# Expert outputs added to x in memory by indirect transfers, routing work spread over expert steps, and an opening that waits bank by bank

## The edit

Outputs. Each expert's output rows are multiplied by their slot's routing weight as they leave PSUM, and an indirect transfer adds them to `x2_dram`, a copy of x in memory that is stored once the first residual is done; slots without a token add to 128 spare rows. The weight of each slot comes from eight small matmuls of the one-hot selection with the weights in three fp16 parts. At the end `xs` is loaded from `x2_dram`; `y_back`, `diag_w` and the row numbers are gone. Empty slots of a gather have an index beyond the bound and bring nothing.

Routing. Expert weights, overflow counts and the last expert's selection come after the second expert's split or in later expert steps; the gated product of the first expert comes before that split.

Opening. The ada product writes 32 rows for each of its four row groups, so two copies take the place of four; the first weight piece is split before the modulation; the first chunk waits for banks of tokens one by one; three matmuls on `ident` are gone there; `spg_b` is loaded later.

```diff
-        y_dram = nc.dram_tensor("y_dram", [(E - 1) * P, D], F32).ap()
+        x2_dram = nc.dram_tensor("x2_dram", [SEQ + P, D], F32).ap()
 ...
# SyncE
                     for t in range(T):
+                        sp.dma_start(x2_dram[t * P:(t + 1) * P, :], xs[:, t, :]).then_inc(s_x1_out, 16)
+                    for t in range(T):
                         sp.wait_ge(s_h2b, H2_DONE[t])
                         sp.dma_start(h2_dram[t * P:(t + 1) * P, :], h2_tok[t][:]).then_inc(s_h2st, 16)
 ...
-            for e in range(12, E - 1):
-                keep_y(e, e % 2, 2 * e + 2)
-            sp.wait_ge(piece_used, moe_piece(E - 1, 3) + 1)
+            sp.wait_ge(piece_used, moe_piece(E - 3, 11) + 1)
             sp.dma_start(fin_b[:], final_g.rearrange("(a d) -> a d", a=1).broadcast_to([P, D])).then_inc(fin_in, 16)
+            sp.wait_ge(y_added[0], 16 * (E // 2))
+            sp.wait_ge(y_added[1], 16 * (E // 2 - 1))
+            for t in range(T):
+                sp.dma_start(xs[:, t, :], x2_dram[t * P:(t + 1) * P, :]).then_inc(s_back[t], 16)
# GpSimd
+            def add_outputs(parity):
+                pool.indirect_dma_start(x2_dram, bass.IndirectOffsetOnAxis(ap=place_v[:, parity, 1:2], axis=0),
+                                        y_rows[:, parity, :], None, bounds_check=SEQ + P - 1,
+                                        compute_op=ALU.add).then_inc(y_added[parity], 16)
+            def fetch_tokens(i, h, fetch=True, add=True, earlier=True):
+                if fetch:
+                    pool.wait_ge(s_xrTh, i * 4 + (2 * h + 4))
+                    pool.wait_ge(gathered[h], i * 16 + (16 + 16 * h))
+                pool.wait_ge(pool_step, i * 2 + (3 + h) + 1)
+                if add:
+                    pool.wait_ge(s_yev, i * 4 + 2 * h)
+                    if earlier:
+                        pool.wait_ge(y_added[h], i * 16)
+                take(i * 2 + (4 + h), h)
+                if fetch:
+                    gather((1 + h) % 2)
+                if add:
+                    add_outputs((1 + h) % 2)
 ...
-            for t in range(T):
-                for c in range(2):
-                    pool.indirect_dma_start(y_back[:, t, c, :], None, y_dram,
-                                            bass.IndirectOffsetOnAxis(ap=row_of[:, 4 * c + t:4 * c + t + 1], axis=0))\
-                        .then_inc(s_back[t], 16)
# ScalarE, opening
-            for j in (2, 3):
-                r = slice(32 * j, 32 * j + 1)
-                nc.scalar.activation(ada0[r, :], bank[r, 7, :], ACT.Copy).then_inc(s_ada_row, 1)
+            nc.scalar.activation(ada0[64:P, :], bank[64:P, 7, :], ACT.Copy).then_inc(s_ada_row, 1)
+            high1(0)
 ...
-                    high1(k // 2)
+                    high1(k // 2 + 1)
# VectorE
                 for half in range(2):
                     cols = slice(half * BANK, (half + 1) * BANK)
-                    v.tensor_tensor(y_rows[:, parity, cols], bank[:, 6 + half, :], g2_b[:, cols], ALU.mult).then_inc(s_yev, 1)
+                    v.scalar_tensor_tensor(out=y_rows[:, parity, cols], in0=bank[:, 6 + half, :], scalar=weight,
+                                           in1=g2_b[:, cols], op0=ALU.mult, op1=ALU.mult).then_inc(s_yev, 1)
 ...
+            low(moe_piece(0, 0), moe_piece(0, 0) + 1)
             for n in range(2):
                 weights_of_choice(n)
             normalise()
+            gated_act(0, 1, FIRST_MOE_PIECE + 8)
+            turned_low(3)
+            for n in (2, 4):
+                low(moe_piece(0, n), moe_piece(0, n) + 1)
+            dve.wait_ge(s_h2st, 16 * T)
             weights_of_experts()
-            rows_of_places()
-            low(moe_piece(0, 0), moe_piece(0, 0) + 1)
-            for n in range(2):
-                rows_of_choice(n)
-            overflows_of_any()
-            overflows_of_experts()
-            turned_low(3)
-            gated_act(0, 1, FIRST_MOE_PIECE + 8)
-            for n in (2, 4):
-                low(moe_piece(0, n), moe_piece(0, n) + 1)
-            last_picks()
-            dve.wait_ge(s_h2st, 16 * T)
-            dve_step_of(0, 0, keep=False)
-            dve_step_of(0, 1, stored=False)
-            dve_step_of(1, 0, stored=False)
+            parts_of_weights()
+            dve_step_of(0, 0, keep=False, after_turn=weights_of_slots)
+            dve_step_of(0, 1, stored=False)
+            overflows_of_any()
+            overflows_of_experts()
+            dve_step_of(1, 0, stored=False)
+            last_picks()
             dve_step_of(1, 1)
 ...
-            def add_back(t):
-                dve.wait_ge(s_back[t], 32)
-                v.scalar_tensor_tensor(out=xs[:, t, :], in0=y_back[:, t, 1, :], scalar=w_tok[:, T + t:T + t + 1],
-                                       in1=xs[:, t, :], op0=ALU.mult, op1=ALU.add).then_inc(s_t1, 1)
             def add_spread(t):
-                dve.wait_ge(s_t1, t + 1)
+                dve.wait_ge(s_back[t], 16)
                 dve.wait_ge(s_last, t + 1)
# TensorE
                 for q in range(4):
                     p = 4 * n + q
-                    if n == 0:
-                        pe.wait_ge(s_hT, max(2 * q + 2, 4))
+                    if n == 0 and q != 1:
+                        pe.wait_ge(s_hT, 2 * q + 2)
                     pe.wait_ge(lo_pool, p + 1)
                     for b in range(4):
+                        if n == 0 and q == 0 and b > 1:
+                            pe.wait_ge(s_hT, b + 1)
 ...
-            pe.wait_ge(s_hT, 1)
-            keep_clock_up(0, 3)
             chunk(0, 0, True)
 ...
-            keep_clock_up(1, 3)
+            for _ in range(3):
+                mm(bank[:, 1, :], ident[:], g2_b[:, 0:BANK], start=True, stop=True)
 ...
             for t in range(T):
                 for half in range(2):
-                    mm(bank[:, 2 * t + half, :], last_spread[:, t, :], y_rows[:, 1, half * BANK:(half + 1) * BANK],
-                       start=True, stop=False)
-                pe.wait_ge(s_back[t], 32)
-                for half in range(2):
-                    m = mm(bank[:, 2 * t + half, :], diag_w[:, t, :], y_back[:, t, 0, half * BANK:(half + 1) * BANK],
-                           start=False, stop=True)
+                    m = mm(bank[:, 2 * t + half, :], last_spread[:, t, :], y_rows[:, 1, half * BANK:(half + 1) * BANK],
+                           start=True, stop=True)
```

More of the change, by code:

```diff
@@ L143, in trunk_kernel @@
     w_tok = keep_late("w_tok", 2 * T, F32)
-    row_of = keep_late("row_of", 2 * T, I32)
-    tok_of = keep_late("tok_of", E, I32)
-    tok_now = keep_late("tok_now", 2, I32)
+    AHEAD = 4
+    places = keep_late("places", 2 * (E + AHEAD), I32)
+    place_now = keep_late("place_now", 2 * 2, I32)
+    slot_w = keep_late("slot_w", E, F32)
     slot_iota = keep_late("slot_iota", P, F32)
@@ L155, in trunk_kernel @@
     head_ones4 = at("head_ones4", A_AT + 2 * KB, [P, P], F32)
-    fin_b = at("fin_b", RING_AT + 8 * KB, [P, D], F32)
-    y_back = at("y_back", RING_AT + 16 * KB, [P, T, 2, D], F32)
+    fin_b = at("fin_b", RING_AT + 16 * KB, [P, D], F32)
     out_sb = at("out_sb", RING_AT + 48 * KB, [P, T, D], F32)
@@ L174, in trunk_kernel @@
     last_spread = at("last_spread", HT_AT + 14 * KB, [P, T, P], F32)
-    diag_w = at("diag_w", HT_AT + 12 * KB, [P, T, P], F32)
+    w_part = at("w_part", HT_AT + 14 * KB, [P, 3, T * E], F16)
+    w_val = at("w_val", HT_AT + 15 * KB, [P, 2, 3, T * E], F16)
     o = [CONST_AT]
@@ L249, in trunk_kernel @@
             "mask_ready", "rank_done", "onehot_ready", "tokens_found", "tok_of_ready", "routing_done"))
+        s_x1_out, s_wval, s_wsum, s_places, s_slotw, s_wnow = map(sem, (
+            "x1_stored", "weight_parts_ready", "slot_weights_summed", "places_ready", "slot_weights_ready",
+            "slot_weight_taken"))
         gathered = [sem("tokens_gathered0"), sem("tokens_gathered1")]
@@ L255, in trunk_kernel @@
             "overflow_weights_in", "overflow_tokens_in", "overflow_pe", "overflow_dve", "overflow_silu"))
-        y_stored = [sem("outputs_stored0"), sem("outputs_stored1")]
-        s_back = [sem(f"outputs_back{t}") for t in range(T)]
+        y_added = [sem("outputs_added0"), sem("outputs_added1")]
+        s_back = [sem(f"x2_back{t}") for t in range(T)]
         s_pick, s_pickT, s_spread = map(sem, ("last_pick_ready", "last_pick_turned", "last_spread_ready"))
-        s_diag_w, s_last = sem("diag_w_ready"), sem("outputs_spread")
-        s_t1, s_t2, s_sq3, s_t3, s_r3, s_t4, out_st = map(sem, (
-            "y2_added", "x2_ready", "x2_squares", "x2_rms", "x2_r_ready", "out_ready", "out_stored"))
+        s_last = sem("outputs_spread")
+        s_t2, s_sq3, s_t3, s_r3, s_t4, out_st = map(sem, (
+            "x2_ready", "x2_squares", "x2_rms", "x2_r_ready", "out_ready", "out_stored"))
         def rt(n):
@@ L275, in k_bank @@
             return (k + 4) % 8
-        row_f, over_f, place_f = routing[:, 23, 0:2 * T], routing[:, 24, :], routing[:, 25, 0:2 * T]
```

(106 more changed lines are left out.)

25 lines of the change are left out of this document (10 added, 15 removed).

## The computation

```python
for l in range(DEPTH):                                   # DEPTH = 1, SEQ = 512, D_MODEL = 1024
    ada = c_act @ w_ada[l] + b_ada[l]
    sh1, sc1, g1, sh2, sc2, g2 = jnp.split(ada, N_ADA, axis=-1)
    h = modulate(rms_norm(x, norm1_g[l]), sh1, sc1)
    proj = h @ w_in[l]                                   # 1024 x 2560
    ...                                                  # gated conv | spatial gating, norm: y
    x = x + g1[:, None, :] * (y @ w_out[l])
    h2 = modulate(rms_norm(x, norm2_g[l]), sh2, sc2)
    x = x + g2[:, None, :] * moe(h2, router_w, router_b, exp_w_gate[l], exp_w_up[l], exp_w_down[l])
return rms_norm(x, final_g)

def moe(...):                                            # 16 experts, top 2 of one group of 4
    combine = grouped_router(hf, router_w, router_b)
    for e in range(N_EXPERTS):
        act = jax.nn.silu(hf @ w_gate[e]) * (hf @ w_up[e])      # D_EXPERT = 512
        out = out + combine[:, e:e + 1] * (act @ w_down[e])
```

## The kernel as it stood

| what | value |
|---|---|
| median of 3 runs | 555.9 us (554.79 to 556.77) |
| profiled execution, its own time | 557.93 us |
| profiled execution, its span | 556.0 us |
| PE busy (matmuls) | 516.4 us, 93% |
| DVE busy | 448.3 us, 81% |
| ACT busy | 304.3 us, 55% |
| POOL busy | 126.5 us, 23% |
| 260 to 300 us: PE, DVE busy | 40.00, 39.45 us |
| 300 to 400 us: PE, DVE busy; DMA | 100.00, 95.07 us; share 1.01, 409 GB/s |
| 530 to 540 us: PE, DVE busy; DMA | 6.71, 4.63 us; share 1.00, 355 GB/s |
| chain that ended last | PE 81%, DVE 9%, DMA 5% |

### One profiled run, no edit

The page is one execution under the profiler, slowest core; times in us unless marked ns, Lnnn a source line. Parts: engine busy times, 40 slices in busy tenths (PEclk is TensorE's granted clock), DMA queues, the critical chain, the costliest instruction groups (busy, mean ns, idle before and its releaser), DMA issues.

```text
span 556.0 us, 6960 instructions
## 1 busy us (share of the span) xinstructions
PE 516.4 (93%) x2434; PEld 407.5 (73%) x2435; DVE 448.3 (81%) x479; ACT 304.3 (55%) x385; POOL 126.5 (23%) x83
## 2 busy tenths in 40 slices
PE   1689999999989999987999999999999999999974
PEld 0168888877867886765888888888888888888731
DVE  1138997866965628999999999999999999999647
ACT  3148404234051209255877778777787778777413
POOL 0018971177430213030111011101111011000140
PEclk9999999999989999997999999999999999999998
DMA  8999827749972423286999999999999999991193
GB/s 326 410 394 416 327 77 286 299 182 377 401 268 79 155 77 114 114 295 222 347 386 426 401 406 409 408 426 406 408 422 418 420 415 414 418 351 41 39 335 156
DMA packets 36842, 170.59 MB, mean 307 GB/s; under 512 B 4346, under 2 KB 5442, under 8 KB 21972
## 3 DMA queue, kind: packets, MB, share of 16 engines
q1 hardware_dynamic: 30096, 153.15, 69.8%
q0 software_dynamic: 3312, 12.06, 5.8%
q10 hardware_dynamic: 3412, 5.08, 2.6%
HBM read 158.20 MB, written 12.08 MB: 306 GB/s over the span
## 4 chain that ended last, share of the span: by engine, by line
PE 81%; DVE 9%; DMA 5%; ACT 1%; issue 1%; SPq 1%; POOL 1%; DVEq 0%; POOLq 0%
PE bank L1398 24%; PE bank L1400 24%; PE bank L1399 24%; DMA ring<-in_w_ada 4%; PE bank L1565 2%; DVE ring_lo L1101 2%; DMA y_back<-y_dram,row_of 2%; PE bank L1591 1%; DVE h_tok L973 1%; PE bank L1539 1%; PE bank L1361 1%; PE bank L1444 1%; DVE out_sb L1300 1%; PE bank L1338 1%; PE bank L1496 1%
## 5 line engine op out<-in xcount | busy, mean ns | idle before, releaser
L607 ACT ACTIVATE w_hi<-ring 128x1024 fp32r<-128x1024 f32 x220 | 218.9, 1058 | 46.4 <-DVE hT_lo L944 15.5
L1101 DVE TENSOR_TENSOR ring_lo<-ring,w_hi 128x2048 fp32r<-128x2048 f32 x96 | 215.4, 2284 | 11.6 <-ACT w_hi L607 11.5
L1398 PE MATMUL bank<-w_hi,xT_hi 128*128 128x512 f32 x256 | 102.2, 399 | 6.7 <-DVE xT_lo L1106 5.5
L502 POOL TENSOR_TENSOR ring_lo<-ring,w_hi 128x1024 fp32r<-128x1024 f32 x28 | 80.3, 2895 | 89.7 <-ACT w_hi L607 89.7
L1400 PE MATMUL bank<-ring_lo,xT_hi 128*128 128x512 f32 x256 | 100.4, 392 | 0.0
L1399 PE MATMUL bank<-w_hi,xT_lo 128*128 128x512 f32 x256 | 100.3, 392 | 0.0
L1398 PEld LDWEIGHTS bank<-w_hi,xT_hi 128*128 128x128 f32 x256 | 48.6, 190 | 17.0 <-DVE xT_lo L1106 6.0
L507 POOL COPY tok_now<-tok_of 128x1 int32 (+1 forms) x15 | 12.5, 838 | 204.3 <-PE bank L1565 182.1
L1400 PEld LDWEIGHTS bank<-ring_lo,xT_hi 128*128 128x128 f32 x256 | 48.5, 189 | 10.5
L1399 PEld LDWEIGHTS bank<-w_hi,xT_lo 128*128 128x128 f32 x256 | 48.6, 190 | 9.5
L1398 PE MATMUL bank<-w_hi,hT_hi 128*128 128x512 f32 x128 | 50.8, 397 | 2.2 <-DVE hT_lo L932 2.1
(11 more groups left out here) (241 smaller groups left out, 655.0 us busy)
## 6 DMA issues: line engine op xcount, KB each, us to landing
ring<-in_exp_w_gate SPq DMA_DIRECT2D x32, 1024.0 KB, 8.3
ring<-in_exp_w_up SPq DMA_DIRECT2D x32, 1024.0 KB, 7.7
ring<-in_exp_w_down SPq DMA_DIRECT2D x32, 1024.0 KB, 8.4
ring<-in_w_ada SPq DMA_DIRECT2D x24, 1024.0 KB, 14.6
ring<-in_w_in SPq DMA_DIRECT2D x10, 1024.0 KB, 18.5
y_dram<-y_rows SPq DMA_DIRECT2D x15, 512.0 KB, 9.2
ring<-in_w_out SPq DMA_DIRECT2D x4, 1024.0 KB, 8.6
xs<-in_x ACTq DMA_DIRECT2D x4, 512.0 KB, 7.4
```

What stands on the lines that cost most here:

```text
L502: nc.gpsimd.tensor_tensor(low_of_piece(p), raw_of(p), w_hi[:, p % SLOTS, :].bitcast(F32), ALU.subtract).then_inc(lo_pool, 1)
L607: nc.scalar.activation(w_hi[:, p % SLOTS, :], raw_of(p), ACT.Copy).then_inc(hi_ready, 1)
L1101: v.tensor_tensor(ring_lo[u][:], ring[:, u, :], w_hi[:, p % SLOTS:p % SLOTS + 2, :].bitcast(F32) .rearrange("p a n -> p (a n)"), ALU.subtr ...
L1398: mm(out_ap, a_hi, b_hi, start=first, stop=False)
```

## On the chip

The edit saved 2.5% of the run time.

| what | before | after |
|---|---|---|
| median | 556.32 us (4 runs, 554.79 to 556.77) | 542.44 us (4 runs, 540.21 to 542.60) |
| ratio, 95% interval | 1 | 0.9746 (0.9714 to 0.9778) |
| profiled execution, span | 556.0 us | 540.6 us |
| profiled execution, its own time | 557.93 us | 542.46 us |

A forecast was written before the change was run, and what follows sets the result against it. The prediction took TensorE, busy for 93% of the span, as the bound. From 555.9 us it took 3 (opening), 4 (routing) and 6 (end), giving 542.9; it said 543.5 us as some may stay in transfers, range 538 to 551.

The forecast's parts named there:

- The bound: Whole kernel: TensorE is busy 93% of the span, so the change pays only where TensorE or the end waits.
- Opening: Before the first projection: starting on two banks with the first weight piece split gives 2.7 us, fewer ada copies 0.6; counted 3.
- Routing: Second expert's start: 5.5 us xT_lo wait and 1.6 us of slow matmuls shrink; about 2 us wait stays; counted 4 us.
- End: Final output tiles: 2 MB read instead of 4, one 1.28 us VectorE pass less per tile; counted 6 us.
- The reserve of 1 us: Kernel end: 6 us counted, less than 7, since the last indirect add may land late.
- The way to slower: Expert steps: 15 indirect adds at 2.5 us more DMA time add 37 us, ring lead absorbs part; near 560 us; slower 0.10.

## Looking back

### Why the prediction was right

The kernel went from 556.32 to 542.44 us (ratio 0.9746, interval 0.9714 to 0.9778). The forecast was 543.5 us with a range of 538 to 551. The main cause is that three stretches in which TensorE or the end of the kernel waited became shorter, while the expert stage between them stayed nearly as it was: the opening alone brought 4.1 us, the new order of the routing work alone 4.0 us, and the outputs with the shorter end the remaining 6.6 us. The first two were measured by kernels of their own, alone and together; the third is what is left:

| part | forecast | measured |
|---|---|---|
| opening alone | 3 us | 4.1 us (ratio 0.9926, 0.9900 to 0.9952) |
| routing order alone | 4 us | 4.0 us (0.9929, 0.9912 to 0.9947) |
| both together | 7 us | 7.6 us (0.9864, 0.9822 to 0.9906) |
| outputs and end, as the rest | 6 us | 6.6 us, by about 3 either way (0.9746 / 0.9864); 7.1 us in the traces of the end |

**The bound.** The prediction said that the change can pay only where TensorE or the end waits, since TensorE is at full pace through the expert steps. This held: in 180 us of that stage TensorE was busy for 180.00 us before and after, and a step took 17.75 us in both. Only the four steps that took over the routing work grew, from 71.0 to 72.0 us in all.

**Opening.** The prediction counted 0.6 us for one copy of the modulation row (ada) on each engine instead of two, and 2.7 us for starting the first projection on two banks of tokens with the first weight piece already split, and rounded to 3 us. Both are in the traces, 0.7 us for the copies and 2.2 us for the earlier start: with the opening alone changed, the start of the ada copies to the end of the modulation product took 1.95 us (32.16 to 34.11) instead of 2.65 us (33.63 to 36.28), and from there to the first projection 3.6 us instead of 5.8 us. The prediction names the three clock-keeping matmuls as what stood ahead of the projection. They ended at 41.95 us, but the low parts of the third and fourth bank ended at 42.00 us, so taking out the matmuls alone would have brought nothing; no run separates the two. Alone the opening brings 4.1 us (2.7 to 5.6), so the term of 3 us was small though inside the interval: the ada copies also began 1.5 us earlier in that execution, for a reason that no run isolates. The prediction also missed a cost. Splitting the first piece on GpSimd ahead of the modulation puts that split beside a tiny VectorE product. In the profiled execution of the full change they began at 35.00 and 35.02 us, the product lasted 2.36 us instead of 0.17 us, and only 1.8 us of the opening's gain was left. When GpSimd was made to wait for the product, it took 0.17 us and the first projection started 1.7 us earlier; the whole time (541.70 us, ratio 0.9724, 0.9683 to 0.9766) did not change beyond its interval. The undersized gain and the missed cost point in opposite ways, and that they partly cancel is luck.

**Routing.** The prediction took TensorE's 5.5 us wait for xT_lo (the low parts of the second expert's tokens, which VectorE writes), and the stretch at half clock behind it, as what could be won; it left a wait of about 2 us for the gated product (the first expert's activation times its second projection), and what it counted in the end, 4 us, leaves about 1 us off for VectorE's later work. With the order alone changed the wait fell to 1.1 us in all, less than expected. The prediction let the product wait until 248.7 us, but that is the end of the turn of the second expert's tokens; TensorE's last product for the first expert ended at 247.8 us. With the order changed the gated product ran at 246.34 us, while that turn was still going (246.04 to 247.08 us). In return VectorE gave back more than expected: waits for its weight splits rose from 1.0 to 3.0 us, and the four steps behind took 2.8 us more in all. The net was 4.0 us by the time of the kernel, 3.3 us between the same places of two traces. The mechanism was right, but that the term of 4 us was met so closely is luck: two errors cancelled. In the full change, where the row numbers are gone and slot weights have come, the two waits are 1.5 and 1.6 us. The half clock went too. The timeline before shows eight matmuls spaced 0.43 us behind the long wait, at a granted clock of 0.50 (1.2 of 2.4 GHz); after, they are spaced 0.23 us. The rows before, with TensorE idle in the first (the first number behind the comma is its busy time, the third from the end the granted clock):

```profile
252.00:254.00 2.00, 0.00 (x0) 0.00 (x0) 1.70 (x10) 1.15 (x2) 0.00 (x0) 0.50 0.96 377
254.00:256.00 2.00, 1.82 (x4) 1.50 (x5) 2.00 (x4) 0.00 (x0) 0.00 (x0) 0.50 0.26 98
```

The Trainium skill, page "TensorE: Matmul & The Clock Gate", Part 1, names the same two levels and lets the lower follow idle time. This case's rows agree: the clock was 1.00 from 248 to 250 us, where the wait of 5.5 us begins, and 0.50 from 252 to 254 us, near its end.

**End.** The prediction had half the bytes and one VectorE pass less per tile. Both matter, by about the same amount as far as the runs tell: with that pass put back into the full change the end grew by 4.0 us in the trace (3.1 us by the ratios), with x2 read twice by 3.5 us (2.7 us). The end differs by up to 2 us between executions of the same instructions, so these sizes are rough; the pace is not, a tile takes 2.52 us instead of 3.84 us and took 3.79 us with the pass put back. The forecast let the adding begin near 534 us and the last product near 545 us. Less the 7.2 us that the rest of the kernel had gained by then these are 526.8 and 537.8 us; they started at 526.81 and 536.53 us. The reserve of 1 us for an indirect add that lands late was not needed in that execution: no tile waited for its data.

**The way to slower.** The prediction feared that the indirect adds would overload the DMA engines in the expert steps, if each cost 2.5 us more DMA time than the plain store did. They are dearer: packets of the software queue take 9.7% instead of 5.8% of the engines' span for no more bytes, an add lands 12.1 us after its issue where a plain store took 9.2 us, and GpSimd spends about 3.3 us on each. An estimate: 9.7% of 540.6 us is 52 us of the 16 engines. The gathers' part, 4.1 of the 11.92 MB, takes 11 us of it at the rate before (5.8% of 556.0 us for 12.06 MB), which leaves 2.8 us for each of the 15 adds; as many bytes take 1.3 us on SyncE's queue (69.8% of 540.6 us for 149.48 MB). That is some 22 us more for the 15, where the fear was 37 us. The loads had that much to spare: SyncE's queue still waits 289.6 us for TensorE to free the ring, before 286.6 us. GpSimd waits for the adds (71.9 us in all), and SyncE's queue at the end, before it reads x2 (25.0 us); TensorE and VectorE show no wait for them. The early steps grew from 71.0 to 72.0 us with the adds, and to 73.5 us in the kernel with opening and routing changed and plain stores, so the adds are not what slowed them, and the later ones kept 17.75 us. How much more the ring could take was not tried.

### What to carry to other kernels

Cost a change by the stretches that have a wait in them, one by one, and leave out a stretch in which the bounding engine is already full, even if another engine gets 67 us more to do in it. At an end that passes tiles from a transfer to VectorE and ScalarE, look at bytes and passes both: here the bytes set when the first tile could start and the passes the pace behind it, and putting either back cost 3 to 4 us. Before moving a GpSimd operation to an earlier place, look at which short VectorE operations will then run beside it.

### What the runs showed of the hardware

A VectorE product of two SBUF operands, 128x8 elements, took 0.17 us when it came before a GpSimd tensor_tensor on SBUF and 2.36 us when it started 0.02 us after one of 2.35 us; they ended within 0.03 us of each other. With the GpSimd instruction made to wait for it, it took 0.17 us. The Trainium skill, page "SBUF — State Buffer", section "SBUF: two separate sides", says that VectorE and GpSimd share a port pair as an exclusive lock, and that the loser is blocked for the whole instruction, also for a VectorE operation with two SBUF inputs. This case's trace agrees, for an operation as short as 0.17 us.

The granted clock behind one wait of TensorE of 2.1 us for low parts that VectorE writes (hT_lo), near 160 us, differs between executions of the same instructions. Windows of the kernel before, and then of the one with the routing order alone changed, which are the same program up to there (granted clock is the third number from the end):

```profile
162.00:164.00 2.00, 2.00 (x6) 1.55 (x7) 2.00 (x1) 1.23 (x2) 1.64 (x1) 0.53 0.27 96
164.00:166.00 2.00, 2.00 (x7) 1.62 (x6) 1.04 (x1) 0.00 (x0) 2.00 (x2) 0.61 0.91 301
```

```profile
162.00:164.00 2.00, 2.00 (x10) 1.61 (x10) 2.00 (x1) 1.18 (x2) 1.69 (x1) 1.00 0.09 37
164.00:166.00 2.00, 2.00 (x10) 1.68 (x9) 0.99 (x1) 0.00 (x0) 2.00 (x2) 1.00 0.70 281
```

The first execution lost 1.6 us there and the second nothing. Of the eight traces three show the fall (the kernel before, the opening alone changed, GpSimd's split held back). The times fit: of 18 executions of the kernel before, the 11 with a mean granted clock of 0.987 or 0.988 have a median of 557.5 us, the 7 with 0.989 to 0.993 one of 555.9 us. The profiled execution of the full change had no such fall (1.00 from 160 to 162 us), so 1.6 us of the 15.4 us between the two spans (556.0 and 540.6 us) is this and not the change; the medians differ by 13.9 us. A comparison of two single traces must take such a stretch out before the rest is read as an effect.

The read of x2 at the end also varies: in the kernel with GpSimd's split held back, one tile came 2.4 us after VectorE was free for it, where in the full change none was waited for. The cause was not looked for.
